# The lower eight heads' share of three output tiles, made beside the last head's scan

**Profile.** How to read it: one execution, slowest core, us unless ns; L and a number is a source line. 1 busy time by engine, 2 the same in 40 slices (tenths; PEclk the granted TensorE clock), 3 DMA queues, 4 the chain that set the end, 5 groups by cost and what they waited for, 6 DMA issues and landing times.

```text
span 2191.9 us, 34099 instructions
## 1 busy us (share of the span) xinstructions
PE 2030.0 (93%) x14339; PEld 1613.4 (74%) x14339; DVE 1277.3 (58%) x2185; ACT 824.7 (38%) x1269; POOL 0.2 (0%) x4
## 2 busy tenths in 40 slices
PE   6998888789999999699999999999999598999997
PEld 4876566567788787488888888888887485787876
DVE  5722677445536566567777777777767733443343
ACT  4364333433314433433433443333333423322323
POOL 0000000000000000000000000000000000000000
PEclk9999899899999999799999999999999698999999
DMA  4331122225534333122121212112212031232321
GB/s 145 99 89 39 59 75 72 67 74 180 151 104 147 95 92 87 45 59 59 49 59 49 59 49 59 49 49 59 59 49 59 10 118 56 58 87 78 87 78 48
DMA packets 286586, 164.59 MB, mean 75 GB/s; under 512 B 6268, under 2 KB 283490, under 8 KB 286434
## 3 DMA queue, kind: packets, MB, share of 16 engines
q1 hardware_dynamic: 286434, 162.41, 25.2%
HBM read 160.29 MB, written 2.10 MB: 74 GB/s over the span
## 4 chain that ended last, share of the span: by engine, by line
PE 74%; DVE 15%; issue 5%; ACT 4%; DMA 2%; SPq 0%; DVEq 0%; ACTq 0%
PE bank L472 18%; PE bank L474 17%; PE bank L473 17%; DVE KC L1823 2%; DVE QQ L1829 2%; DVE QC L1825 2%; PE bank L489 2%; PE bank L491 1%; PE bank L490 1%; PE bank L939 1%; DMA stage<-in_w_up 1%; PE bank L867 1%; PE bank L850 1%; PE bank L613 1%; ACT wh L1004 1%
## 5 line engine op out<-in xcount | busy, mean ns | idle before, releaser
L1444 DVE TENSOR_TENSOR wl<-stage,wh 128x1024 fp32r<-128x1024 f32 (+1 forms) x248 | 301.1, 1215 | 610.8 <-ACT wh L1004 610.8
L472 PE MATMUL bank<-hh,wh 128*128 128x512 f32 x1408 | 580.8, 413 | 31.4 <-DVE hl L1465 15.1
L1004 ACT ACTIVATE wh<-stage 128x1024 fp32r<-128x1024 f32 (+1 forms) x248 | 260.5, 1052 | 789.8 <-PE bank L474 542.9
L474 PE MATMUL bank<-hh,wl 128*128 128x512 f32 x1408 | 554.2, 394 | 0.0
L473 PE MATMUL bank<-hl,wh 128*128 128x512 f32 x1408 | 553.7, 393 | 0.0
L472 PEld LDWEIGHTS bank<-hh,wh 128*128 128x128 f32 x1408 | 266.7, 189 | 101.5 <-issue 37.3
L474 PEld LDWEIGHTS bank<-hh,wl 128*128 128x128 f32 x1408 | 266.8, 189 | 58.2
L473 PEld LDWEIGHTS bank<-hl,wh 128*128 128x128 f32 x1408 | 267.8, 190 | 48.1 <-issue 0.7
L472 PE MATMUL bank<-gh,wh 128*128 128x512 f32 x432 | 172.7, 400 | 17.3 <-DVE gl L1723 7.4
L473 PE MATMUL bank<-gl,wh 128*128 128x512 f32 x432 | 170.6, 395 | 0.0
L474 PE MATMUL bank<-gh,wl 128*128 128x512 f32 x432 | 170.2, 394 | 0.0
(11 more groups left out here) (319 smaller groups left out, 2675.2 us busy)
## 6 DMA issues: line engine op xcount, KB each, us to landing
stage<-in_hg_w_in SPq DMA_DIRECT2D x80, 512.0 KB, 3.7
stage<-in_ada_w SPq DMA_DIRECT2D x48, 512.0 KB, 3.8
stage<-in_w_up SPq DMA_DIRECT2D x44, 512.0 KB, 5.3
stage<-in_ft_w_in SPq DMA_DIRECT2D x32, 512.0 KB, 3.9
stage<-in_w_in SPq DMA_DIRECT2D x28, 512.0 KB, 3.7
stage<-in_w_down SPq DMA_DIRECT2D x16, 512.0 KB, 3.8
stage<-in_hg_w_out SPq DMA_DIRECT2D x16, 512.0 KB, 3.8
stage<-in_ft_w_out SPq DMA_DIRECT2D x16, 512.0 KB, 3.8
```

The lines of the kernel that those rows point to most:

```text
L472: pe.matmul(bank[t % NLIN][:], wh[:, s, k, :], xh[:, k, :], start=a, stop=False)
L474: mm = pe.matmul(bank[t % NLIN][:], wl[:, s, k, :], xh[:, k, :], start=False, stop=b)
L1004: do(A.activation(wh[:, l % NSPLIT, 0:nk, :], stage[:, u["slot"], 0:nk, :], ACT.Copy), "hi_ready")
L1444: do(X.tensor_tensor(wl[:, l % NSPLIT, 0:nk, :], stage[:, u["slot"], 0:nk, :], wh[:, l % NSPLIT, 0:nk, :].bitcast(F32), ALU.subtract), f"s ...
```

**Starting point.**

| what | value |
|---|---|
| median of 3 runs | 2191.68 us (2191.27 to 2195.78) |
| the profiled execution, its own time and its span | 2193.52 us, 2191.9 us |
| TensorE busy over the span | 2030.0 us, 93% |
| VectorE, ScalarE busy | 1277.3 us (58%), 824.7 us (38%) |
| granted TensorE clock over the span | 0.963 |
| chain that ended last, by engine | PE 74%, DVE 15%, issue 5%, ACT 4%, DMA 2% |
| one split of a unit's weights: ScalarE L1004, VectorE L1444 | 1.05 us, 1.22 us |

**Reference program.**

```python
def chunk_scan(q, k, v, g, s0):
    ...
    def step(S, inp):
        qc, kc, vc, gc = inp
        b = jnp.cumsum(gc, axis=-2)
        ...
        o = (jnp.einsum('bhts,bhsv->bhtv', scores, vc)
             + jnp.einsum('bhtc,bhcv->bhtv', qc * jnp.exp(b), S))
        ...
        return S_new, o
    ...

def hgrn_readout(o, z, norm_g, w_out):
    y = rms_norm(o, norm_g).astype(z.dtype) * jax.nn.silu(z)
    B, H, N, d = y.shape
    return jnp.transpose(y, (0, 2, 1, 3)).reshape(B, N, H * d) @ w_out
```

**Patch.** The units of the first three output tiles are put in another order: the three units over the lower heads first, then the three over the upper heads; tiles 3 to 7 keep theirs. Beside the last head's scan TensorE takes a step of the scan after every k block of the three early units. The high and low parts of heads 0 to 7 are made at the head of the last round of the loop on ScalarE and VectorE. The splits of the three next units' weights are put behind the last `place_keys` on ScalarE and behind the last `states` on VectorE.

```diff
+EARLY = 3
...
-    for n in range(KT):
+
+    for n in range(EARLY):
+        add("hg_w_out", (0, 8), n * P, "h", stop=False)
+    for n in range(EARLY):
+        add("hg_w_out", (8, 8), n * P, "g", start=False, back=EARLY - 1 - n)
+    for n in range(EARLY, KT):
         add("hg_w_out", (0, 8), n * P, "h", stop=False)
         add("hg_w_out", (8, 8), n * P, "g", start=False)
...
+        def behind(t):
+
+            return tiles[t][1:] if T_HO <= t < T_HO + EARLY else tiles[t]
...
-            def unit(u, first_x=None, between=iter(()), ks=None):
+            def unit(u, first_x=None, between=iter(()), ks=None, slots=(1, 5)):
...
-                    if k % 4 == 1:
+                    if k in slots:
                         next(between, None)
...
+            def heads_in(u, k):
+                pe.wait_ge(S("y_lo"), k + 1 + (8 if u["x"] == "g" else 0))
+
             for h in range(HG + 1):
                 steps = scan(h - 1) if h else iter(())
                 if h < HG:
...
                         units_to(t + i, None, steps)
+                else:
+
+                    next(steps, None)
+                    for n in range(EARLY):
+                        unit(units[pos[0]], heads_in if n == 0 else None, steps, slots=range(KT))
+                        pos[0] += 1
                 for _ in steps:
                     pass
             meansq(HG - 1)
...
             for n in range(KT):
                 t = T_HO + n
-                for _ in range(2):
+                for _ in range(1 if n < EARLY else 2):
                     unit(units[pos[0]], heads_in if n == 0 else None)
                     pos[0] += 1
...
             def finish_tile(t):
 
 
-                for l in tiles[t]:
+                for l in behind(t):
...
+            def y_high(h):
+                act.wait_ge(S("y_norm"), h + 1)
+                if h >= 8:
+                    act.wait_ge(S("y_lo"), h - 7)
+                src = yA[:, h, :] if h < 8 else yB[:, h - 8, :]
+                dst = hh[:, h, :] if h < 8 else gh[:, h - 8, :]
+                do(A.activation(dst, src, ACT.Copy), "y_hi")
+
             for h in range(HG + 1):
                 t = T_HG + 5 * h
+                if h == HG:
+
+                    for k in range(8):
+                        y_high(k)
...
                     place_keys(h - 1, 0)
                     place_keys(h - 1, 1)
+                if h == HG:
+                    for l in range(tiles[T_HO][0], tiles[T_HO][0] + EARLY):
+                        high(l + NSPLIT)
...
             head_root(HG - 1)
-            for h in range(HG):
...
+            for h in range(8, HG):
+                y_high(h)
...
             for h in range(HG + 1):
                 t = T_HG + 5 * h
                 g = h - 1
+                if h == HG:
+                    for k in range(8):
+                        head_low(k)
                 if h:
                     start(g)
...
                 if h:
                     states(g)
+                if h == HG:
+                    for l in range(tiles[T_HO][0], tiles[T_HO][0] + EARLY):
+                        weight_low(l + NSPLIT)
...
             head_norm(HG - 1)
-            for g in range(HG):
+            for g in range(8, HG):
                 head_low(g)
```

More of the change, by code:

```diff
@@ L110, in make_units, with add @@
     units, tiles = [], []
-    def add(w, rows, col, x, start=True, stop=True, ctx=False):
+    def add(w, rows, col, x, start=True, stop=True, ctx=False, back=0):
         if start:
             tiles.append([])
-        tiles[-1].append(sum(u["lin"] for u in units))
-        units.append(dict(w=w, rows=rows, col=col, x=x, start=start, stop=stop, lin=True,
-                          tile=len(tiles) - 1, ctx=ctx))
+        tile = len(tiles) - 1 - back
+        tiles[tile].append(sum(u["lin"] for u in units))
+        units.append(dict(w=w, rows=rows, col=col, x=x, start=start, stop=stop, lin=True, tile=tile, ctx=ctx))
     raws = [dict(w="ada_w", layer=l, rows=(4 * kh, 4), col=j * 2 * P, lin=False, raw=(l * BLOCKS + j) * 2 + kh)
@@ L906, in _ @@
             meansq(HG - 1)
-            def heads_in(u, k):
-                pe.wait_ge(S("y_lo"), k + 1 + (8 if u["x"] == "g" else 0))
             def turn_x(k):
@@ L1880, in head_norm, with head_low @@
                 do(X.tensor_tensor(y, y, rsy[:, 1, :], ALU.mult), "y_norm")
+            def head_low(g):
+                dve.wait_ge(S("y_hi"), g + 1)
+                y = yA[:, g, :] if g < 8 else yB[:, g - 8, :]
+                hi_, lo_ = (hh[:, g, :], hl[:, g, :]) if g < 8 else (gh[:, g - 8, :], gl[:, g - 8, :])
+                do(X.tensor_tensor(lo_, y, hi_.bitcast(F32), ALU.subtract), "y_lo")
             for h in range(HG + 1):
```

**Effect.** Run time stayed within half a per cent, down by 0.35%.

| | before | after |
|---|---|---|
| median | 2191.85 us (2190.88 to 2195.78, 6 runs) | 2185.03 us (2178.57 to 2188.59, 6 runs) |
| ratio | | 0.9965, 95% interval 0.9952 to 0.9978 |
| span of the profiled execution | 2191.9 us | 2176.9 us |
| from the common product ahead of the change to the eighth residual behind w_out | 140.11 us | 133.79 us |

What follows compares the result with a forecast made beforehand. It took the last head's scan, a chain mostly on VectorE, and the square, mean and root behind it as the limit, not TensorE: -10.3 + 3.0 + 1.0 + 1.2 = -5.1 us, so 2186.5 us, between 2182.5 and 2191.

Steps and rivals of the forecast that it cites:

- The 10.3 us that are hidden: Last head's scan: of 16.4 us of moved products, 6.1 us come behind the scan's output, so 10.3 us are hidden.
- VectorE's chain later by 3.0 us: Head of the last scan's chain: eight low parts on VectorE take 4.9 us where 1.9 us were idle, costing 3.0 us.
- The blocks between the scan's steps, 1 us more: Last head's scan: k blocks between levels fit VectorE's pace; those between keys, states, inside and output cost 1 us.
- the higher clock: Scan's small products: a denser TensorE should run them at a higher clock, counted within the 1 us for the blocks.
- The split ahead of the square, 1.2 us: Before the last square: ScalarE's split of the third weight waits for the third unit, costing 1.2 us more.
- a pause that stays: Behind the last head's mean's product: TensorE's pause stays, with the 6.1 us of products ahead of it.
- The clock behind the pause: First output products behind the pause: the clock starts at half again, as before, so nothing is won there.

**Why the time came out where it did.**

The main cause is that 45 of the 72 moved products run while TensorE would have waited for VectorE's scan, 45 x 0.228 = 10.3 us, and about 4 us of that are paid back. From the last common product ahead of the change to the eighth residual of w_out the traces show 140.1 us before and 133.8 us after. Two early units in place of three gave 133.0 us in that stretch, and the same 45 products with their sums thrown away gave 138.5 us: so it is the moving of the products, not TensorE's denser work, that makes the gain, and the third unit has no part in it. The products' worth beside the scan was measured by itself: two units beside the scan and one behind the mean's product gave a stretch 10.9 us shorter than all three behind it, as much as two units' 48 products.

- **The 10.3 us that are hidden.** The forecast counted the steps left in the scan and took only fifteen k blocks for hidden; the last block of the second unit and the third unit would come behind the output. That held. The third unit's products start from 1731.3 to 1736.5 us, behind the output and ahead of the mean's product.
- **VectorE's chain later by 3.0 us.** It was 2.9 us: eight low parts in 4.9 us, less 1.9 us that were idle. ScalarE's eight high parts fitted its idle time.
- **The blocks between the scan's steps, 1 us more.** The forecast let those between the levels fit VectorE's pace. That held: VectorE's last masked copy starts 32.09 us behind the common product, and just as late with the same low parts and nothing beside the scan. The 1 us for the blocks from the keys to the output was mis-sized: the output came 2.4 us later and not 4.0, as against the kernel before the blocks cost -0.5 us. They put the start of the transposed keys 0.9 us later; from there to the output's end it then took 6.92 us in place of 8.34, with nine products more, at a granted clock of 1.00 (2.4 GHz) in place of 0.64. The forecast had named the higher clock and given it too little. But that the blocks themselves bring a gain is not shown: with the same low parts and nothing beside the scan the tail took 7.89 us at 0.77, and the mean's product came 41.54 us behind the common one; with the 45 products beside the scan and the third unit behind the mean's product it was 41.51. Against that run the blocks cost nothing and bring nothing. With the discarded products alone, nothing else changed, the tail was at 1.00 too, and the mean's product came 0.7 us sooner than before. The Trainium skill, in "TensorE: Matmul & The Clock Gate" (Part 1: The HAM clock gate), says that the gate goes by how busy TensorE has been recently; by that a filler that nobody uses would raise the clock as well, and that run agrees.
- **The split ahead of the square, 1.2 us, and a pause that stays.** TensorE's last product of the third unit starts at 1736.5 us and ends at 1736.9, the mean's product starts at 1738.6, and the pause behind it is 4.3 us as before. From the output's end to the first product behind the pause it takes 13.25 us in place of 6.12; 27 products are 6.2 of the 7.1 us, so the split cost 1.0 us.
- **The clock behind the pause.** It started at half as forecast, and stayed there longer than before, for 14 products in place of 11, 0.2 us more for each: the 72 products, 16.4 us, took back 15.8. Behind a pause of the same length it was 10 products with two early units and 6 with the discarded products. The four products between 14 and 10 make up the 0.8 us by which two units beat three. What set these counts is not shown.

In sum -5.1 us were forecast; the stretch shows -6.3 us and the medians -6.8 us (95% interval of the ratio 0.9952 to 0.9978). The 1.5 us by which the blocks' term was off, less the 0.5 us of clock behind the pause and with small terms (0.2 us), are the difference to the stretch.

What the forecast took for lost, the third unit and the split ahead of the mean's product and the empty pause with the half clock behind it, can be had by one more arrangement: with the third unit behind the mean's product, and ScalarE's square ahead of the later splits, the mean's product no longer waits for that unit, the unit fills the pause, and the clock stays at 1.00 behind it. The kernel took 2177.3 us, ratio 0.9922 (0.9898 to 0.9945), 15.5 us less than before in the stretch. With all three units in the pause and none under the scan it took 2191.0 us and 4.6 us less in the stretch.

What stays open: why the executions of this kernel differ among themselves by up to 10 us. In the six traces the common product ahead of the change, behind code that is the same in all, came between 1689.9 and 1694.9 us, and from the eighth residual to the end it took 353.2 to 358.8 us; no run was made on that. Open, too, is what sets when the clock comes up behind the pause.

**What to carry to other kernels.**

Count how many slots a chain really has before moving work beside it: what does not fit runs behind the chain's end, and if it stands in program order ahead of the chain's last step it delays that step by its own length, here 27 products and 6.2 us. Put the surplus behind the instruction that the next pause waits for, so that it fills the pause, and look at the other engines' order too: a copy that waits for the surplus must not stand ahead of a copy that the chain waits for. When the whole time scatters by more than the effect, read the effect between two common instructions of the traces; such a stretch of one trace still carries the clock's own scatter, here 6 to 14 products at half, or 1.6 us.

**What was not expected of the hardware.**

With nine large products among its small ones the scan's tail ran faster than without them: in the four kernels that had them it took 6.9 us at a granted clock of 1.00, in the two without 8.34 us at 0.64 and 7.89 us at 0.77. Products whose sums were thrown away did it as well. The gain of 1.0 to 1.4 us is mostly taken back, as the blocks ahead put the tail's start 0.8 to 0.9 us later. When the clock came up behind the pause did not follow how dense the work ahead of it was: with the discarded products it was after 6 products, with the third unit, 24 products back to back at the full clock just ahead of the mean's product, after 14.
